# Expert-weight loads, scatter pads and list order in an encoder block with 32 routed experts

## The diff under test

Nine experts instead of five are loaded straight from f32, so the first ring round has no copy in DRAM. Experts 3 to 6 are issued by GpSimd in quarters, one per token tile of the output projections, 7 and 8 behind that stage. The bf16 copy is spread over fewer steps of the attention sweep. All scatters pass over rows whose index is beyond a bound: pads in the scatters of `y` and `yq`, and in the list scatters every entry that isn't overflow (the rank now counts downwards in the index, so that these lie past the bound). The list scatters begin behind expert 5 instead of expert 0, and their indices are computed in the expert stage. The overflow's rows and weights are asked for at experts 22 and 25 instead of 27 and 28. In the attention sweep VectorE copies the transposed key before it updates the state. The one-hot rows are bf16 and have three buffers.

```diff
-NDIR = 5
+NDIR = 9
...
-        prank = [r42("prank_%d" % i) for i in range(2)]
+        prank = [r42("prank_%d" % i) for i in range(3)]
...
-        oh32 = [A("oh32_%d" % i, [128, 2, GN, 32], F32) for i in range(2)]
+        oh32 = [A("oh32_%d" % i, [128, 2, GN, 32], BF16) for i in range(3)]
...
         def dve_gla(e, n):
-            b = BW(n, 4)
-            if b is not None:
-                e.wait_ge(s("p_U"), 2 * (b + 1))
-                dve_state(e, 1, 15 - b, b, 6 + b % 2)
             b = BW(n, 1)
             if b is not None:
...
                 e.tensor_copy(out=krt[b % 2][:, :], in_=Pb[6 + b % 2][:, 0:256]).then_inc(s("v_krt"), 1)
+            b = BW(n, 4)
+            if b is not None:
+                e.wait_ge(s("p_U"), 2 * (b + 1))
+                dve_state(e, 1, 15 - b, b, 6 + b % 2)
...
-                if n % 5 == 1 and 60 <= n < 196:
+                if n % 8 == 5 and 60 <= n < 196:
                     e.wait_ge(s("p_s"), n)
-                    stage_w(e, 3 * NDIR + 46 + (n - 61) // 5)
+                    stage_w(e, 3 * NDIR + 46 + (n - 61) // 8)
...
-                if n % 6 == 4 and n >= 214:
+                if n % 6 == 4 and 220 <= n < 256:
                     e.wait_ge(s("p_s"), n)
-                    stage_w(e, 3 * NDIR + 73 + (n - 214) // 6)
+                    stage_w(e, 3 * NDIR + 63 + (n - 220) // 6)
...
-            elif i == NPRE:
-                e.wait_ge(s("p_mix"), 2 * NT)
-            elif i > NPRE:
-                x_done(e)
-                e.wait_ge(s("p_h2tr"), NT)
-                for b in range(NHB):
-                    e.wait_ge(s("d_h2%d" % b), 16 * (NT // NHB))
...
             staged(e, 0)
-            for i in range(NPRE, NRING):
-                load_w(e, i)
...
-            for q in range(2):
-                if q:
-                    e.wait_ge(s("p_mix"), 26)
-                    for i in range(3, NDIR):
-                        for c in range(4):
-                            direct_w(e, i, c)
-                e.wait_ge(s("v_gp"), 2 * (q + 1))
-                value_rows(e, q, 0).then_inc(s("g_pl"), 1)
-                value_rows(e, q, 1).then_inc(s("g_pl"), 1)
-                for k in range(2):
-                    e.wait_ge(s("v_PL"), 2 * q + k + 1)
-                    place_rest(e, q, k).then_inc(s("g_pl"), 1)
+            for t in range(3, NT):
+                e.wait_ge(s("p_mix"), 2 * t)
+                late_w(e, t - 3)
+                if t == 12:
+                    e.wait_ge(s("v_gp"), 2)
+                    for k in range(2):
+                        value_rows(e, 0, k).then_inc(s("g_pl"), 1)
+                if t == 14:
+                    for k in range(2):
+                        e.wait_ge(s("v_PL"), k + 1)
+                        place_rest(e, 0, k).then_inc(s("g_pl"), 1)
+            for j in range(NT - 3, 16):
+                late_w(e, j)
+            staged(e, 1)
+            e.wait_ge(s("p_mix"), 2 * NT)
+            for c in range(4):
+                direct_w(e, 7, c)
+            e.wait_ge(s("v_gp"), 4)
+            for k in range(2):
+                value_rows(e, 1, k).then_inc(s("g_pl"), 1)
+            for k in range(2):
+                e.wait_ge(s("v_PL"), 3 + k)
+                place_rest(e, 1, k).then_inc(s("g_pl"), 1)
+            x_done(e)
+            e.wait_ge(s("p_h2tr"), NT)
+            for b in range(NHB):
+                e.wait_ge(s("d_h2%d" % b), 16 * (NT // NHB))
+            for c in range(4):
+                direct_w(e, 8, c)
+
+        def late_w(e, j):
+            if j == 8:
+                staged(e, 0)
+            if j in (8, 12):
+                for t in range(3):
+                    x_stored(e, NXB + 3 * (j // 4 - 2) + t)
+            direct_w(e, 3 + j // 4, j % 4)
...
-                if t in (14, 15):
-                    for j in range(3):
-                        x_stored(e, NXB + 3 * (t - 14) + j)
-                    load_w(e, NDIR + t - 14)
...
-            dve_route_pos(e, c, 2)
             e.wait_ge(s("p_rank"), 4)
...
                 place_rows(e, q, k).then_inc(s("v_PL"), 1)
-            if q < 2:
-                dve_route_pos(e, c, q)
...
-            c.step(e.scalar_tensor_tensor(out=eidx[:, :, 0:n], in0=prank[q % 2][:, :, 0:n], scalar=64.0, in1=eidx[:, :, 0:n],
+            c.step(e.scalar_tensor_tensor(out=eidx[:, :, 0:n], in0=prank[q][:, :, 0:n], scalar=-64.0, in1=eidx[:, :, 0:n],
                                           op0=ALU.mult, op1=ALU.add))
...
             e.indirect_dma_start(out=out_d[:, :], out_offset=bass.IndirectOffsetOnAxis(ap=LX[:, ORDER[i], 0:1], axis=0),
-                                 in_=yb[:, b, :], in_offset=None, compute_op=ALU.add).then_inc(s(YS[b][0]), 16)
+                                 in_=yb[:, b, :], in_offset=None, bounds_check=last_row, oob_is_err=False,
+                                 compute_op=ALU.add).then_inc(s(YS[b][0]), 16)
...
             e.indirect_dma_start(out=out_d[:, :], out_offset=bass.IndirectOffsetOnAxis(ap=LX[:, 32 + q, 0:1], axis=0),
-                                 in_=yq[:, q % 2, :], in_offset=None, compute_op=ALU.add).then_inc(s("d_yq"), 16)
+                                 in_=yq[:, q % 2, :], in_offset=None, bounds_check=last_row, oob_is_err=False,
+                                 compute_op=ALU.add).then_inc(s("d_yq"), 16)
...
+            over_rows_end = e.to_reg(64 * (S_LEN - CAP) - 1)
+            last_row = e.to_reg(S_LEN - 1)
...
-                if i == 0:
+                if i == 5:
                     e.wait_ge(s("d_cgla"), 32)
                     e.wait_ge(s("v_pos"), 3)
-                if i < NT:
+                if 5 <= i < 5 + NT:
                     for k in range(2):
-                        e.indirect_dma_start(out=lst[:, :], out_offset=bass.IndirectOffsetOnAxis(ap=posA[:, k, i:i + 1], axis=0),
-                                             in_=ent[:, i, k, :], in_offset=None).then_inc(s("d_wo"), 16)
-                if i == NE - NHS - 1:
+                        e.indirect_dma_start(out=lst[:, :], out_offset=bass.IndirectOffsetOnAxis(ap=posA[:, k, i - 5:i - 4], axis=0),
+                                             in_=ent[:, i - 5, k, :], in_offset=None, bounds_check=over_rows_end,
+                                             oob_is_err=False).then_inc(s("d_wo"), 16)
+                if i == 22:
...
-                if i == NE - NHS:
+                if i == 25:
                     with e.If(n0 > 0):
                         e.wait_ge(s("d_wo"), LISTS + 16)
-                        e.wait_ge(s("p_xtr"), tr_no(NE - NHS))
+                        e.wait_ge(s("p_xtr"), 5 * 6 + 1)
...
+                if 1 <= i <= 3:
+                    dve_route_pos(e, c, i - 1)
...
-    rtc[:, 12:44] = np.arange(32)
+    rtc[:, 12:44] = 64 * (S_LEN - 1) + np.arange(32)
```

More of the change, by code:

```diff
@@ L337, in stage_w @@
                         ).then_inc(s("d_wbf%d" % (j // 3 >= NHALF)), 16)
+        DIRS = (("d_dir0", 192),) * 3 + (("d_dir1", 128),) * 2 + (("d_wbf0", 48 * (NHALF - NDIR) + 128),) * 2 + (("d_wbf1", 48 * (NE - NHALF) + 128),) * 2
         def direct_w(e, i, c):
@@ L341, in direct_w @@
                         in_=bass.AP(wexp_d, ORDER[i] * 128 * 6144 + c * 1536, [[6144, 128], [1, 1536]])
-                        ).then_inc(s("d_dir%d" % (i >= 3)), 16)
+                        ).then_inc(s(DIRS[i][0]), 16)
         def staged(e, half):
@@ L1329, in value_rows @@
             return e.tensor_tensor(out=OV[q % 2][:, 0:n, k, :].rearrange("p j (c e) -> p j c e", c=5),
-                                   in0=bcast_ap(oh32[q % 2][:, k, 0:n, :], [[32, n], [0, 5], [1, 32]]),
+                                   in0=bcast_ap(oh32[q][:, k, 0:n, :], [[32, n], [0, 5], [1, 32]]),
                                    in1=bcast_ap(VL[:, t0:t0 + n, k, :], [[10, n], [1, 5], [0, 32]]), op=ALU.mult)
@@ L1335, in place_rows @@
             return e.tensor_tensor(out=PL[q % 2][:, 0:n, k, :], in0=bcast_ap(cpl[:, 40:200], [[0, n], [1, 160]]),
-                                   in1=bcast_ap(prank[q % 2][:, k, 0:n], [[1, n], [0, 160]]), op=ALU.is_equal)
+                                   in1=bcast_ap(prank[q][:, k, 0:n], [[1, n], [0, 160]]), op=ALU.is_equal)
         def place_rest(e, q, k):
@@ L1521, in dve_out @@
             e.tensor_copy(out=flagI[:, 0:1], in_=flagF[:, 1:2]).then_inc(s("v_flag"), 1)
+            return c
         def bl(ap2, k):
@@ L1559, in dve_route_top @@
             for k, eq in ((0, eq1), (1, eq2)):
-                c.done(e.tensor_tensor(out=oh32[q % 2][:, k, 0:n, :].rearrange("p j (g e) -> p j g e", g=4),
+                c.done(e.tensor_tensor(out=oh32[q][:, k, 0:n, :].rearrange("p j (g e) -> p j g e", g=4),
                                        in0=bcast_ap(eq[:, 0:n, :], [[8, n], [0, 4], [1, 8]]), in1=oh_b(q, n), op=ALU.mult))
             c.here()
-            e.tensor_tensor(out=AbA[:, t0:t0 + n, :], in0=oh32[q % 2][:, 0, 0:n, :], in1=oh32[q % 2][:, 1, 0:n, :], op=ALU.add).then_inc(s("v_Ab"), 1)
```

(42 more changed lines are left out.)

## The computation

```python
def reference(x, ...):
    h = rms_norm(x, norm1_gain[l])
    x = x + hybrid_mixer(h, ...)      # gated linear attention (both directions) + latent attention, one output projection
    h = rms_norm(x, norm2_gain[l])
    x = x + hierarchical_moe(h, ...)
    return x

def hierarchical_moe(h, ...):         # 4 groups of 8 experts, D_EXPERT = 256
    ...
    p_group = softmax(t @ w_router_group + b_router_group)
    g_onehot = one_hot(argmax(p_group), N_GROUPS)
    p_e = softmax(logits_e of the chosen group)
    top_v, top_i = top_k(p_e, 2);  top_v = top_v / sum(top_v)
    gate = ...                        # (T, G, EPG), 2 nonzeros per token
    for gi in range(N_GROUPS):
        hid = silu(einsum('td,edf->tef', t, w_expert_gate[gi])) * einsum('td,edf->tef', t, w_expert_up[gi])
        hid = hid * gate[:, gi, :, None]
        out = out + einsum('tef,efd->td', hid, w_expert_down[gi])
```

## The kernel as it stood

| | before |
|---|---|
| median of 3 runs | 1031.22 us (1029.1 to 1033.08) |
| profiled execution, its time | 1027.69 us |
| its span, slowest core (core 2) | 1026.1 us |
| spans of the eight cores | 990.8 to 1026.1 us |
| granted TensorE clock, eight cores | 0.859 to 0.883 |
| PE / ACT / DVE / POOL busy on core 2 | 747.4 / 544.2 / 464.0 / 390.3 us |
| bytes moved by core 2's DMA engines | 163.71 MB |
| queue q0 (issued by GpSimd), share of 16 engines | 59.7% |
| queue q1 (issued by SyncE), share of 16 engines | 25.3% |

### Profiler output for the unedited kernel

One profiled execution on the slowest core, in us unless ns is written; L12 is line 12 of the kernel. 1 busy time (PEld: TensorE's weight loads), 2 busy tenths in 40 slices (PEclk: granted clock), 3 DMA queues, 4 the chain that ended last, 5 costly groups with the idle time before them and its releaser, 6 DMA issues.

```text
span 1026.1 us, 21599 instructions; the slowest of 8 cores (990.8 to 1026.1 us)
## 1 busy us (share of the span) xinstructions
PE 747.4 (73%) x6828; PEld 464.9 (45%) x6828; DVE 464.0 (45%) x1050; ACT 544.2 (53%) x911; POOL 390.3 (38%) x549
## 2 busy tenths in 40 slices
PE   1688868998889999999998973425645656567562
PEld 1354533344556666555654532424433444455441
DVE  4598984955444555453544677741101111122120
ACT  2689975566889999795994642012212112123120
POOL 1466562012773445443421014025253545333351
PEclk9899998899999999796999996658868788788895
DMA  8499999679746899999968839927999999999975
GB/s 194 123 157 160 138 110 119 106 107 109 81 77 102 118 115 137 128 122 139 155 88 232 298 138 225 251 60 115 194 193 206 194 234 210 242 258 243 269 128 108
DMA packets 55166, 163.71 MB, mean 160 GB/s; under 512 B 9592, under 2 KB 10360, under 8 KB 54672
## 3 DMA queue, kind: packets, MB, share of 16 engines
q0 software_dynamic: 27472, 88.60, 59.7%
q1 hardware_dynamic: 26432, 70.57, 25.3%
q10 hardware_dynamic: 1152, 3.15, 1.1%
HBM read 189.39 MB, written 76.53 MB: 259 GB/s over the span
## 4 chain that ended last, share of the span: by engine, by line
PE 35%; SPq 19%; DVE 11%; issue 11%; ACT 10%; DMA 10%; POOL 2%; DVEq 1%; ACTq 1%; POOLq 0%
SPq L1286 19%; PE pb L1069 8%; ACT pbuf L1112 5%; PE pb L1355 4%; PE pb L1085 4%; PE pb L753 3%; DMA wsl<-w_bf 3%; DMA wv<-w_v 2%; DMA hq<-h_rows,LX 2%; PE pb L744 2%; PE pb L1738 2%; DMA hs<-h_rows,LX 2%; PE pb L770 1%; PE pb L764 1%; DMA wsl<-w_exp,fI 1%
## 5 line engine op out<-in xcount | busy, mean ns | idle before, releaser
L1112 ACT ACTIVATE pbuf<-pb 128x1024 bf16<-128x1024 f32 x256 | 255.1, 1023 | 38.7 <-PE pb L1069 33.8
L1069 PE MATMUL pb<-qhT,khT 96*128 96x512 bf16 x512 | 162.9, 401 | 4.4 <-ACT pbuf L1112 3.1
L1787 ACT ACTIVATE xT<-pb 128x1024 bf16<-128x1024 bf16 x32 | 32.8, 1024 | 210.4 <-PE pb L1712 151.3
L1085 PEld LDWEIGHTS pb<-vo,pbuf 128*128 128x128 bf16 x2048 | 101.6, 100 | 70.5 <-issue 16.0
L335 POOL DMA_DIRECT2D w_bf<-w_exp x81 | 44.1, 544 | 185.4 <-PE pb L1069 82.0
L1644 POOL DMA_INDIRECT out<-yb,LX x32 | 51.5, 1608 | 162.8 <-DMA out<-yq,LX 65.6
L1085 PE MATMUL pb<-vo,pbuf 128*128 128x65 bf16 x2048 | 109.2, 197 | 3.7 <-issue 3.1
L1738 PE MATMUL pb<-xT,wsl 128*128 128x160 bf16 x1024 | 104.3, 269 | 3.3 <-DMA wsl<-w_bf 3.2
L1831 DVE TENSOR_SCALAR yb<-pb,LX 128x512 f32<-128x512 f32 x32 | 24.0, 751 | 174.6 <-PE pb L1749 155.3
L1738 PEld LDWEIGHTS pb<-xT,wsl 128*128 128x128 bf16 x1024 | 95.2, 116 | 14.7 <-issue 9.4
L1712 PE MATMUL pb<-ident,hs 128*128 128x128 bf16 x256 | 26.6, 266 | 81.8 <-DMA hs<-h_rows,LX 69.0
(11 more groups left out here) (293 smaller groups left out, 1503.1 us busy)
## 6 DMA issues: line engine op xcount, KB each, us to landing
w_bf<-w_exp POOLq DMA_DIRECT2D x81, 512.0 KB, 8.2
wsl<-w_bf SPq DMA_DIRECT2D x100, 384.0 KB
xt<-x SPq DMA_DIRECT2D x16, 512.0 KB, 12.6
X<-x SPq DMA_DIRECT2D x16, 512.0 KB, 7.4
out<-X SPq DMA_DIRECT2D x16, 512.0 KB, 7.4
wsl<-w_exp POOLq DMA_DIRECT2D x20, 384.0 KB, 13.7
h_rows<-hb SPq DMA_DIRECT2D x16, 256.0 KB, 6.0
wsl<-w_bf ACTq DMA_DIRECT2D x8, 384.0 KB
```

The source lines that it names most:

```text
L1069: ins = e.matmul(PA[n % 2][:, kt * 512:(kt + 1) * 512], lhsT=khT[0:96, h, k * 128:(k + 1) * 128], rhs=qhT[0:96, h, qb * 512:(qb + 1) * 512 ...
L1085: ins = e.matmul(P[4 + par][:, q * 66:q * 66 + 65], lhsT=pbuf[m % 4][:, kt * 512 + q * 128:kt * 512 + (q + 1) * 128], rhs=vo[:, k, h, 0:65 ...
L1112: e.activation(out=pbuf[n % 4][:, :], in_=PA[n % 2][:, :], func=AF.Exp, scale=scale).then_inc(s("a_p"), 1)
```

## Expected

Transfers, not TensorE, were taken to bound the expert stage. Lists 28 us, pads 13, overflow 9.4 and routing 4 sum to 55; against perhaps 5 us of later start, 50 were taken: 981 us, between 955 and 1010.

## Timing with the edit

The edit saved 6.4% of the run time.

The changed kernel takes 965.65 us (median of 4 runs, 959.74 to 968.04) against 1032.15 us beside it; the ratio is 0.9356, 95% interval 0.9297 to 0.9416. The forecast was 981 us, between 955 and 1010: the direction and the range hold, the gain is 66.5 us where 50 were forecast. The ratios leave out runs in which one die was slower at a lower clock, or that took over 1.5% more than the fastest of their kernel, while the medians in us hold all runs, so that the two differ by some us in places.

The account below looks back on a forecast made before the run.

Parts of the forecast that it names:

- The pads: Expert stage, result scatters: pad rows no longer written, 3.1 MB, or 13 us at 242 GB/s.
- That transfers bound the experts and that the list scatters lower their rate: Expert stage: DMA engines full, not TensorE; without list packets the first 130 us run at 242 GB/s, 28 us less.
- the step that failed: Expert stage, GpSimd's queue: nearly all list packets go, counted as 3,749 of its 7,744; behind the 28 us gain.
- The overflow tile: Overflow tile: no longer waits for its weights, 9.4 us, more because its request comes earlier.
- The routing: VectorE's routing chain: two index computations leave, 2.2 us and about 0.8 us of small steps each; 4 us counted.
- The attention sweep at nothing: Attention sweep: the change of order gains nothing, since ScalarE sets the pace there.
- The cost in the output projections: Output projections: four more f32 loads, where slices show room, and perhaps 5 us of later start.
- the 41 forecast: Expert stage: 28 us from list packets that go and 13 us from pads.
- The floor that the prediction saw in the other cores: Other cores, without the overflow wait: they set a floor near 1014 minus some 40 us.

## Review

### Why the prediction was right in direction and range, and where it was off

**The cause of the result.** Most of the 66 us, 50 to 59, come from rows passed over in scatters while the DMA engines are full. With neither pass-over and everything else changed the kernel takes 1016.0 us, a ratio of 0.9932 to the old kernel; with both it is 965.7 us and 0.9356. That is 59 us by the ratios and 50 by the times. The larger part is the lists: to let the 32 scatters of 128 entries of 8 bytes write nothing but overflow made the old kernel, alone, 31 us faster (ratio 0.9695), and writing the entries again cost the changed kernel 36 us. The pads of the result scatters are worth 19 us (changed kernel with the pads written again: 987.6 us, ratio 0.9542). What ends sooner is TensorE's wait for the gathered rows of the experts. Two lines of the view of waits of core 2, 640 to 1030 us (engine, line, what, total us, times, longest), the kernel before and then the changed one:

```profile
PE pb L1712 <- DMA hs<-h_rows,LX: 69.0, 18, 10.5
PE pb L1721 <- DMA hq<-h_rows,LX: 48.9, 7, 8.4
```

```profile
PE pb L1729 <- DMA hs<-h_rows,LX: 37.6, 17, 5.4
PE pb L1738 <- DMA hq<-h_rows,LX: 33.6, 6, 6.5
```

They fall by 46.7 us together, and the experts of core 2 by 49.0 us. With neither pass-over they are 123.3 us, as much as the 117.9 before.

**That transfers bound the experts and that the list scatters lower their rate: right.** The prediction read 191 GB/s in the first half of 700 to 960 us and 242 in the second and priced the lists at 28 us. The runs gave 31 (lists passed over in the old kernel) and 36 (lists written again in the changed one). The halves aren't as clean as it took them: it placed 31 list scatters in the first, but of the 32 only 24 are issued by 830 us and the last at 866 us. The Trainium skill ("DMA: Bandwidth & Descriptors", section Specifications) gives 512 B as the smallest transfer at line rate, with a read-modify-write below it. The runs agree that such writes are dear: 4,096 of 8 bytes, 0.03 MB, cost over 30 us. That it is the read-modify-write was not tried.

**Why it works: the step that failed.** The prediction said that nearly all list packets go, and counted them as 3,749 of the 7,744 in GpSimd's queue. Those 3,749 are the packets under 512 B of all queues. In the packet records of the kernel before, 1,379 of them are SyncE's and 2,370 GpSimd's, nearly all of 4 or 8 B, and the list entries are 512 packets of 64 B. And none of them went: the changed kernel has 53,438 packets on core 2, 10,425 of them under 512 B, whether its lists are written or passed over; passed over, the 512 list packets carry 32 B (one 36 B). Nor do they hold an engine for long: from 720 to 800 us before, 208 packets of 64 B took 15 ns each, 3 us of the 1,280 that 16 engines have there. So what the entries cost is not their place in their own queue, but what goes on in the other packets while they are written. The lines below are queue q1, the weights, in the DMA view of core 2 from 720 to 800 us (packets, MB, share of 16 engines): first the kernel before, then the changed kernel, the changed one with the lists written again, and the old one with the lists passed over.

```profile
q1 hardware_dynamic: 3577, 9.77, 54.4%
```

```profile
q1 hardware_dynamic: 5311, 14.50, 60.9%
```

```profile
q1 hardware_dynamic: 3631, 9.91, 57.8%
```

```profile
q1 hardware_dynamic: 4435, 12.11, 52.5%
```

The share times 80 us times 16 engines, by the MB, is the engine time of one MB of weights: 71 us before, 54 after, 75 with the lists written again, 55 with the lists passed over in the old kernel. The weight packets are of 3,072 B in all four. Beside the list writes they take about a third longer in the mean, 217 ns before against 164 after, but not each of them: the median is 121 ns in both, and those of over 500 ns are 10% before and 4% after. What holds these few up is open. With only the result scatters' pads written again it is 56 (11.95 MB at 52.6%), so the pads don't do this.

**The pads: right in kind, small in size.** Forecast were 3.1 MB and 13 us. They were 4.19 MB, since all eight quartets and 32 experts count and not only the six and 25 within 700 to 960 us; at the changed kernel's 250 to 280 GB/s these are 15 to 17 us, and 19 us were measured, give or take 11. The number could be had ahead of the run: 32 experts of 128 rows and 32 more each in the shared blocks are 5,120 rows, two experts for each of 2,048 tokens are 4,096 of them, and one of core 2 is overflow, which leaves 1,025. That the shared scatter holds back the next result scatter once in four experts was seen rightly: GpSimd waits 39.2 us for it on core 2 with the pads passed over and 68.9 us with them written, but how much of the 19 us is this wait and how much the bytes is not separated.

**The overflow tile: right.** Forecast were 9.4 us and more; the end of core 2 got 9.5 us shorter (35.1 to 25.6 us), as the request went out 32 us ahead of its use. It is 25 to 27 us in every profile with the earlier request, and 39.5 us with the old one and only the lists passed over.

**The routing: right in kind.** Forecast were 4 us for index computations moved out of VectorE's chain; the stretch from the last projection to the first expert fell by 6.5 us on core 2 and 5.7 us in the median. The bf16 one-hot rows are in there too, and no run separates them.

**The attention sweep at nothing: wrong.** The prediction put the change of order there at nothing, as ScalarE sets the pace, and had no term for the thinner staging. ScalarE's exponentials do take 255 of the sweep's 297 us (median of the cores), but TensorE is busy for 269 of them, so that its stops aren't hidden: ScalarE waited 33.8 us for TensorE's scores on core 2 before and 15.1 after. The sweep ended 9.6 us earlier there, 18.7 us in the median of the cores. Which part of the change did it, the length of the sweep tells (first to last matmul of the scores, median of the cores): 297 us in the kernel before, in that with only the lists passed over and in the changed one with the old staging and loads; 275 or 276 us in the changed kernel and in the three that differ from it in the scatters alone; 279.5 us with the key copy behind the state update. So the thinner staging carries most of it, with a DMA share from 240 to 530 us of 0.87 on core 2 before and 0.65 after.

How, is known in part. The windows of core 2 before show one place where time is lost (us, TensorE busy and count, granted clock, DMA share, GB/s): TensorE has a short gap, and the clock falls to half for about 14 us, with the DMA engines full.

```profile
415.00:420.00 5.00, 4.89 (x70) 1.00 0.99 121
420.00:425.00 5.00, 3.40 (x37) 0.78 1.02 138
425.00:430.00 5.00, 5.00 (x40) 0.50 1.00 117
430.00:435.00 5.00, 5.00 (x40) 0.50 1.02 120
435.00:440.00 5.00, 4.93 (x58) 0.85 1.01 125
```

In that gap the timeline has the wait below (idle before the instruction, and what ended it), which no semaphore explains:

```profile
423.16 0.49 PE L1085 MATMUL pb<-vo,pbuf 128*128 128x65 bf16 x6 [1.60 <-issue]
```

The Trainium skill ("TensorE: Matmul & The Clock Gate", Part 1) says that the throttled clock is the default and that activity releases it; the trace agrees, as the half clock (1.2 GHz) comes with the gap and ends under steady work. Over 400 to 480 us the granted clock of core 2 was 0.83 and 0.84 before, with a DMA share of 1.00, and 0.91 and 1.00 after, with 0.70 and 0.66. But the clock is not the whole of it. The half clock takes 22 us of the sweep before and 7 after in the median of the cores, and TensorE's busy time there falls by 8 us (269 to 261), where the sweep got 21 us shorter; the rest is time in which TensorE waits. How the thinner staging removes those gaps, through less full DMA engines, through the fetch of instructions or through less work of GpSimd for the staging, was not tried.

**The cost in the output projections: right that there is one, too small in size.** "Perhaps 5 us of later start" was forecast, as the slices showed room. The projections grew by 14.0 us on core 2 (11.6 in the median): ScalarE now waits 20.5 us for stores of the normalized rows to free their buffers, and the chain of core 2 has one such piece, beside the straight loads:

```profile
558.08 21.60 DMA h_rows<-hb
```

The two misses, 21 us gained in the sweep and 12 lost here, offset each other in part. With the loads and the staging as before and all else changed, the first expert starts 13 us later (680 instead of 667 us), but the time, a ratio of 0.9405 (0.9276 to 0.9534), can't be told from the 0.9356 of the change. So what nine straight loads instead of five are worth at the end is open, between a loss of 10 and a gain of 20 us.

**The sum.** Core 2 gained 60.6 us in the profiles, against a forecast of 50. The experts gave 8 us more than the 41 forecast, the routing 2.5 more and the sweep 9.6 that weren't in the sum, and the projections took 9 more than the 5. So the total is nearer than its terms, and part of that is luck. The medians of the runs differ by 66.5 us. The floor that the prediction saw in the other cores, 1014 less some 40 us, was put too high: the slowest of them spans 939 us after, and core 2 with its overflow is still the last by 26 us.

### What to carry to other kernels

Where DMA engines are full and yet move fewer bytes in one stretch than in another, look for tiny writes beside the bulk. Their own bytes and packets look harmless, and the price is in the time that other packets take, so divide a large queue's engine time by its MB in both stretches. Let a scatter pass over what needs not be written, by a bound on the index and an order of the indices that puts the useless ones past it. And a DMA-bound stage isn't the only one to gain from thinner transfers: the attention sweep, where TensorE and ScalarE are busy nearly all the time, went from 297 to 275 us here when weight transfers left it. Before a count of packets is given to a queue, see whether the view counts one queue or all.

### What was not expected of the hardware

- 4,096 written entries of 8 bytes raise the engine time of one MB of weight packets from 54 or 55 us to 71 to 75 us, by more packets of over 500 ns and with the median packet unchanged at 121 ns; the same entries passed over do not.
- A row passed over in a scatter stays in the count of packets as one under 512 B (10,425 with pads passed over, 9,400 with pads written, 53,438 in all in both), with 8 of its 4,096 bytes (84.39 and 88.58 MB in GpSimd's queue).
- The sweep of the kernel before shows about 14 us at half clock with one gap of 1.60 us.
